# Latent attention of the prompt: values by pairs of heads, alternating between the halves of the array

**Profiler page.** The page is one execution under the profiler, slowest core; times in us unless marked ns, Lnnn a source line. Parts: engine busy times, 40 slices in busy tenths (PEclk is TensorE's granted clock), DMA queues, the critical chain, the costliest instruction groups (busy, mean ns, idle before and its releaser), DMA issues.

```text
span 2954.0 us, 53031 instructions
## 1 busy us (share of the span) xinstructions
PE 2737.9 (93%) x17564; PEld 2528.0 (86%) x17564; DVE 1453.4 (49%) x2602; ACT 936.7 (32%) x2032; POOL 259.6 (9%) x684
## 2 busy tenths in 40 slices
PE   6899989989999999999988999898998999999997
PEld 5876779867789899999988668797777989999997
DVE  5644322244455673755647342213445556647375
ACT  3334322345531331222233332233455123223132
POOL 3100100110000110101001001002000001001010
PEclk8989989999999999999989899899999999999998
DMA  3221113431122222222223102145111322222222
GB/s 122 54 67 32 43 47 89 139 108 50 40 72 76 62 78 65 77 66 75 61 66 66 39 25 64 38 125 172 39 48 40 91 69 65 70 75 75 66 71 77
DMA packets 379120, 206.95 MB, mean 70 GB/s; under 512 B 66694, under 2 KB 368892, under 8 KB 378962
## 3 DMA queue, kind: packets, MB, share of 16 engines
q1 hardware_dynamic: 351842, 185.88, 22.5%
q10 hardware_dynamic: 22528, 10.75, 1.2%
q0 software_dynamic: 4592, 8.35, 0.9%
HBM read 186.53 MB, written 20.56 MB: 70 GB/s over the span
## 4 chain that ended last, share of the span: by engine, by line
PE 84%; DVE 5%; issue 4%; ACT 4%; DVEq 2%; DMA 1%; ACTq 0%; SPq 0%; POOLq 0%; POOL 0%
PE ps L610 22%; PE ps L614 21%; PE ps L611 21%; PE ps L727 2%; PE ps L812 1%; PE ps L783 1%; PE ps L698 1%; PE ps L665 1%; PE ps L725 1%; PE ps L668 1%; PE ps L810 1%; DVE w_lo L1735 1%; PE tp L711 1%; ACT d_s L1362 1%; PE ps L919 1%
## 5 line engine op out<-in xcount | busy, mean ns | idle before, releaser
L610 PE MATMUL ps<-hn_hi,w_hi 128*128 128x328 f32 x2848 | 912.1, 327 | 26.4 <-issue 11.1
L611 PE MATMUL ps<-hn_lo,w_hi 128*128 128x328 f32 x2848 | 885.4, 316 | 0.0
L614 PE MATMUL ps<-hn_hi,w_lo 128*128 128x328 f32 x2848 | 667.9, 316 | 0.0
L1735 DVE TENSOR_TENSOR w_lo<-w_raw,w_hi 128x1024 fp32r<-128x1024 f32 x300 | 367.1, 1224 | 516.5 <-ACT w_hi L1277 512.1
L1277 ACT ACTIVATE w_hi<-w_raw 128x1024 fp32r<-128x1024 f32 x300 | 316.6, 1057 | 863.6 <-PE ps L614 644.5
L610 PEld LDWEIGHTS ps<-hn_hi,w_hi 128*128 128x128 f32 x2848 | 545.1, 191 | 52.1 <-issue 46.3
L611 PEld LDWEIGHTS ps<-hn_lo,w_hi 128*128 128x128 f32 x2848 | 546.2, 192 | 1.9
L614 PEld LDWEIGHTS ps<-hn_hi,w_lo 128*128 128x128 f32 x2848 | 491.1, 191 | 0.0
L610 PE MATMUL ps<-s_hi,w_hi 128*128 128x328 f32 x704 | 221.9, 321 | 18.6 <-DVE w_lo L1735 14.1
L611 PE MATMUL ps<-s_lo,w_hi 128*128 128x328 f32 x704 | 221.4, 320 | 0.0
L614 PE MATMUL ps<-s_hi,w_lo 128*128 128x328 f32 x704 | 167.8, 321 | 0.0
(11 more groups left out here) (347 smaller groups left out, 4097.7 us busy)
## 6 DMA issues: line engine op xcount, KB each, us to landing
w_raw<-in_w_in SPq DMA_DIRECT2D x98, 512.0 KB
w_raw<-in_w_up SPq DMA_DIRECT2D x88, 512.0 KB
w_raw<-in_w_down SPq DMA_DIRECT2D x32, 512.0 KB
out<-tok_out ACTq DMA_DIRECT2D x32, 256.0 KB, 2.3
k_past<-in_cache_a_k SPq DMA_DIRECT2D x16, 512.0 KB, 5.2
v_past<-in_cache_a_v SPq DMA_DIRECT2D x16, 512.0 KB, 3.8
w_raw<-in_w_a_br SPq DMA_DIRECT2D x16, 512.0 KB
w_raw<-in_w_out SPq DMA_DIRECT2D x16, 512.0 KB
```

What stands on the lines that cost most here:

```text
L610: mm(dst[:, c, :], w_hi[:, slot, k, :], x_hi[:, k, cols], start=(k == 0), stop=False)
L611: mm(dst[:, c, :], w_hi[:, slot, k, :], x_lo[:, k, cols], start=False, stop=False)
L614: last = mm(dst[:, c, :], w_lo[:, slot, k, :], x_hi[:, k, cols], start=False, stop=(k == nk - 1))
L1735: tt(w_lo[:, slot], w_raw[:, slot], w_hi[:, slot].bitcast(F32), ALU.subtract).then_inc(w_split[slot], 1)
```

**Timings so far.**

| what | value |
|---|---|
| time, median of 3 runs | 2953.32 us (2951.71 to 2954.91) |
| the profiled execution | 2955.57 us, its span 2954.0 us |
| TensorE (PE) busy | 2737.9 us, 93% of the span |
| VectorE (DVE) busy | 1453.4 us, 49% |
| ScalarE (ACT) busy | 936.7 us, 32% |
| GpSimd (POOL) busy | 259.6 us, 9% |
| mean granted TensorE clock | 0.947 of full speed |
| the chain that ended last | PE 84%, DVE 5%, issue 4%, ACT 4% |

**Computes.**

```python
def mla_attention(q_nope, q_pe, k_nope, k_pe, v, q_pos, k_pos):
    scale = (NOPE_B + ROPE_B) ** -0.5
    k_chunk = k_pos // CHUNK
    def block(qs, pos):
        qn, qp = qs
        s = (jnp.einsum("bqhn,bkhn->bhqk", qn, k_nope)
             + jnp.einsum("bqhe,bke->bhqk", qp, k_pe)).astype(jnp.float32) * scale
        mask = k_chunk[None, :] <= (pos // CHUNK)[:, None]
        p = jax.nn.softmax(jnp.where(mask, s, -jnp.inf), axis=-1)
        return jnp.einsum("bhqk,bkhe->bqhe", p, v).astype(v.dtype)
    return over_query_blocks(block, (q_nope, q_pe), q_pos)
```

**Patch.** Probabilities of three heads are kept in a packed ring: `mla_eT` now holds, per head, the 10 blocks of 128 keys by 128 queries in rows by key tile (`mla_row`), and `mla_eM` the 16 meta keys by 512 queries. The value matmuls of a pair of heads are issued together, after the last step of the pair and behind the score and gate matmuls of the next pair's first step: per head one matmul over the meta keys (512 columns) and one for each key tile (128, 256, 384 and 512 columns), the two heads taking turns and writing PSUM rows 0 to 63 and 64 to 127 of one bank. VectorE copies 128 x 512 to `obT` once a pair. ScalarE copies the transposed blocks of a step to the ring in two or three instructions (the meta keys, then at most two blocks at once), before in two. GpSimd's staging is gone: scores and values read `qbT`, `vb_tok` and `vb_meta` in place.

```diff
-        mla_eT, = run(names["ukT"][0], ("mla_eT", [P, 2, QT + 1, P]))
-        mla_vs, = run(names["mla_eT"][1], ("mla_vs", [P, 2, QT + 1, VB]))
-        mla_qs, = run(names["uk"][0], ("mla_qs", [P, 2, SEQ]))
+        mla_eT, = run(names["o_lat"][0], ("mla_eT", [P, 3, QT * (QT + 1) // 2 * P]))
+        mla_eM = run(names["uk"][0], ("mla_eM0", [META, SEQ]), ("mla_eM1", [META, SEQ]))
+        mla_eM += run(names["mla_eT"][1], ("mla_eM2", [META, SEQ]))
...
-        def mla_out(u):
-            return (ps[:, 3, 0:P], ps[:, 2, 256:256 + P])[u % 2]
+        def mla_block(k, i):
+            return QT * k - k * (k - 1) // 2 + i - k
+        def mla_row(h, k):
+            return mla_eT[:, h % 3, P * mla_block(k, k):P * (mla_block(k, QT - 1) + 1)]
+        def mla_turned(h, i, k0, k1):
+            first, last = mla_block(k0, i), mla_block(k1 - 1, i)
+            return mla_eT[:, h % 3].rearrange("p (b n) -> p b n", n=P)[:, first:last + 1:max(last - first, 1)]
...
 # TensorE
-                def values(i2, u):
-                    hh, i = divmod(u, QT)
-                    step = l * H * QT + i2 * 2 * QT + u
-                    if i == 0:
-                        e.wait_ge(a["vs"], l * H + i2 * 2 + hh + 1)
-                    e.wait_ge(a["pT"], step + 1)
-                    e.wait_ge(a["out_done"], step - 1 if u else step)
-                    if u % QT == 1:
-                        e.wait_ge(a["max"], step + 3)
-                    e.sem_inc(past_wait, 1)
-                    out = mla_out(u)[VB * hh:VB * (hh + 1)]
-                    mm(out, mla_vs[0:META, hh, 0, :], mla_eT[0:META, u % 2, 0, :], start=True, stop=False)
-                    for k in range(i + 1):
-                        last = mm(out, mla_vs[:, hh, 1 + k, :], mla_eT[:, u % 2, 1 + k, :], start=False, stop=(k == i))
+                def values(i2):
+                    e.wait_ge(a["pT"], l * H * QT + (i2 + 1) * 2 * QT)
+                    e.wait_ge(a["out_done"], l * (H // 2) + i2)
+                    e.sem_inc(past_wait, 1)
+                    for k in (None, *reversed(range(QT))):
+                        for hh in range(2):
+                            h = i2 * 2 + hh
+                            v = slice(h * VB, (h + 1) * VB)
+                            out = ps[VB * hh:VB * (hh + 1), 3, (0 if k is None else P * k):SEQ]
+                            if k is None:
+                                mm(out, vb_meta[0:META, v], mla_eM[h % 3][:], start=True, stop=False)
+                            else:
+                                last = mm(out, vb_tok[:, k, v], mla_row(h, k), start=False, stop=(k == 0))
                     last.then_inc(a["out"], 1)
...
+                for g in range(3):
+                    scores(g, first=g < 2)
+                for g in range(H * QT):
+                    if 0 < g < H * QT - 2:
+                        scores(g + 2)
+                    late_part(g)
+                    if g and g % (2 * QT) == 0:
+                        values(g // (2 * QT) - 1)
+                    turn(g)
+                values(H // 2 - 1)
...
 # ScalarE
-                    act(mla_eT[0:META, u % 2, 0, :], tpt[0][0:META, 0, :], ACT.Copy)
-                    act(mla_eT[:, u % 2, 1:2 + i, :], tpt[0][:, 1:2 + i, :], ACT.Copy).then_inc(a["pT"], 1)
+                    last = act(mla_eM[h % 3][:, P * i:P * (i + 1)], tpt[0][0:META, 0, :], ACT.Copy)
+                    for k in range(0, i + 1, 2):
+                        over = min(k + 2, i + 1)
+                        last = act(mla_turned(h, i, k, over), tpt[0][:, 1 + k:1 + over, :], ACT.Copy)
+                    last.then_inc(a["pT"], 1)
...
 # VectorE
-                def outputs(i2, u):
-                    hh, i = divmod(u, QT)
-                    e.wait_ge(a["out"], l * H * QT + i2 * 2 * QT + u + 1)
-                    e.sem_inc(past_wait, 1)
-                    rows = slice(VB * hh, VB * (hh + 1))
-                    copy(one(obT[rows, ds(i2, 1), i * P:(i + 1) * P]), mla_out(u)[rows]).then_inc(a["out_done"], 1)
+                def outputs(i2):
+                    e.wait_ge(a["out"], l * (H // 2) + i2 + 1)
+                    e.sem_inc(past_wait, 1)
+                    copy(obT[:, i2, :], ps[:, 3, 0:SEQ]).then_inc(a["out_done"], 1)
...
 # GpSimd
-                stage_heads("mla", l, slice(0, NOPE + ROPE), qbT, mla_qs, False)
```

More of the change, by code:

```diff
@@ L178, in build @@
         ckv_tok, = run(ZX, ("ckv_tok", [P, len(TILES), KV_LORA + ROPE]))
-        mla_eT, = run(names["ukT"][0], ("mla_eT", [P, 2, QT + 1, P]))
-        mla_vs, = run(names["mla_eT"][1], ("mla_vs", [P, 2, QT + 1, VB]))
-        assert names["mla_vs"][1] <= names["ukT"][1]
-        mla_qs, = run(names["uk"][0], ("mla_qs", [P, 2, SEQ]))
+        mla_eT, = run(names["o_lat"][0], ("mla_eT", [P, 3, QT * (QT + 1) // 2 * P]))
+        mla_eM = run(names["uk"][0], ("mla_eM0", [META, SEQ]), ("mla_eM1", [META, SEQ]))
+        mla_eM += run(names["mla_eT"][1], ("mla_eM2", [META, SEQ]))
+        assert names["mla_eM2"][1] <= names["ukT"][1]
         c_past, kr_past, c_mn = run(ZX, ("c_past", [P, 4, KV_LORA]), ("kr_past", [P, 4, ROPE]), ("c_mn", [P, KV_LORA]))
@@ L290, in build @@
             att[kind] = {n: sem(f"{kind}_{n}") for n in
-                         ("qs", "scores", "max", "exp", "p", "turned", "pT", "out", "out_done")}
-        att["mla"]["vs"] = sem("mla_vs")
+                         ("scores", "max", "exp", "p", "turned", "pT", "out", "out_done")}
+        att["diff"]["qs"] = sem("diff_qs")
         qa_mm, qa_done = sem("qa_mm"), sem("qa_done")
@@ L355, in late_units, with mla_scores @@
             return ((0, 0), (0, 1), (1, 2), (2, 3), (3, 5), (5, 6), (6, 7), (7, 8))[u]
-        def mla_scores(u):
-            return ps[:, 0:3, :].rearrange("p b n -> p (b n)")[:, 512 * (u % 2):512 * (u % 2) + PM]
-        def mla_out(u):
-            return (ps[:, 3, 0:P], ps[:, 2, 256:256 + P])[u % 2]
+        def mla_scores(g):
+            return ps[:, 0:3, :].rearrange("p b n -> p (b n)")[:, 512 * (g % 2):512 * (g % 2) + PM]
+        def mla_block(k, i):
[5 more added lines that the diff above has]
+            return mla_eT[:, h % 3].rearrange("p (b n) -> p b n", n=P)[:, first:last + 1:max(last - first, 1)]
         def gate_place(t):
@@ L683, in mla_prompt, with scores, turn @@
                 a = att["mla"]
-                def scores(i2, u, first=False):
-                    hh, i = divmod(u, QT)
+                rows = slice(0, NOPE + ROPE)
+                def scores(g, first=False):
+                    h, i = divmod(g, QT)
                     n = META + P * (i + 1)
-                    step = l * H * QT + i2 * 2 * QT + u
-                    if i == 0:
[L690 to L693, removed]
+                    e.wait_ge(a["max"], l * H * QT if first else l * H * QT + g - 1)
                     e.sem_inc(past_wait, 1)
-                    rows = slice(0, NOPE + ROPE)
-                    for c, (lo, hi) in enumerate(((0, min(n, 512)), (512, n))):
+                    q = qbT[rows, h, META + P * i:META + P * (i + 1)]
+                    for lo, hi in ((0, min(n, 512)), (512, n)):
                         if lo < hi:
-                            last = mm(mla_scores(u)[:, lo:hi], mla_qs[rows, hh, P * i:P * (i + 1)],
-                                      one(kbT[rows, ds(i2 * 2 + hh, 1), lo:hi]), start=True, stop=True)
+                            last = mm(mla_scores(g)[:, lo:hi], q, kbT[rows, h, lo:hi], start=True, stop=True)
                     last.then_inc(a["scores"], 1)
[L702 to L706, removed]
+                def turn(g):
+                    i = g % QT
+                    e.wait_ge(a["p"], l * H * QT + g + 1)
+                    e.wait_ge(a["pT"], l * H * QT + g)
                     e.sem_inc(past_wait, 1)
-                    p = ms[:, u % 2]
+                    p = ms[:, g % 2]
                     mm(tpt[0][0:META, 0, :], p[:, 0:META], ident, is_transpose=True, start=True, stop=True)
@@ L712, in turn, with late_part @@
                     last.then_inc(a["turned"], 1)
-                def values(i2, u):
-                    hh, i = divmod(u, QT)
-                    step = l * H * QT + i2 * 2 * QT + u
-                    if i == 0:
-                        e.wait_ge(a["vs"], l * H + i2 * 2 + hh + 1)
-                    e.wait_ge(a["pT"], step + 1)
-                    e.wait_ge(a["out_done"], step - 1 if u else step)
-                    if u % QT == 1:
-                        e.wait_ge(a["max"], step + 3)
-                    e.sem_inc(past_wait, 1)
-                    out = mla_out(u)[VB * hh:VB * (hh + 1)]
-                    mm(out, mla_vs[0:META, hh, 0, :], mla_eT[0:META, u % 2, 0, :], start=True, stop=False)
-                    for k in range(i + 1):
-                        last = mm(out, mla_vs[:, hh, 1 + k, :], mla_eT[:, u % 2, 1 + k, :], start=False, stop=(k == i))
+                def values(i2):
+                    e.wait_ge(a["pT"], l * H * QT + (i2 + 1) * 2 * QT)
```

(118 more changed lines are left out.)

**Forecast.** TensorE was taken to bound the latent attention: about 19 us a layer less value work, minus 5 us for gaps, gives 14 us net, 28 us for two layers. Predicted 2925 us, range 2906 to 2944.

**Effect.** The edit saved 1.4% of the run time.

The changed kernel takes 2912.35 us (median of 4 runs, 2909.28 to 2913.43) against 2953.37 us for the kernel before: a ratio of 0.986, 95% interval 0.9842 to 0.9877, or 41.0 us less. The profiled execution of the changed kernel has a span of 2910.0 us, 44.0 us under that of before.

A forecast was written before the change was run, and what follows sets the result against it.

The forecast's parts named there:

- The mechanism: Latent attention: same columns in 5 value matmuls a head instead of 14, consecutive ones writing different array halves and overlapping.
- the overlap: Value matmuls in different array halves run together: about 14.3 us for eight heads instead of 28.6 us in series.
- 14.3 us of value work a layer: Latent attention, TensorE: eight heads' value matmuls cost about 14.3 us if the halves overlap, 28.6 us in series.
- values in series: Eight heads' value matmuls without overlap: 28 records of 128 columns a head at 0.128 us, 28.6 us.
- Value work on TensorE: Latent attention: value work takes 33.6 us a layer before; TensorE should lose about 19 us a layer.
- Gaps: Latent attention: new waits and steps emptied of values leave TensorE idle at times; 5 us a layer taken off.
- the wait for the copies of a pair: Values wait four times a layer for the last copy of a pair, about 1 us each.
- the loop that it named second: Maximum, exponential, scaling and transpose: without values, a step of about 2 us leaves TensorE nearly as short, opening gaps.
- the rest of TensorE's work: TensorE matmuls other than the values: no change in their cost entered the sum; no size given.
- Staging of GpSimd: Latent attention: GpSimd's staging copies vanish but lie off the path; no gain counted.
- The way to slower: Steps bound by the loop, granted clock falling in gaps, batches in series before transposes: about 2965 us; slower 0.05.

**Why the prediction was right.**

It forecast 2925 us, 2906 to 2944, and the kernel took 2912.35 us: the way and the range held, the gain was 41.0 us where 28 were forecast. The mechanism held too; 8.5 us of the gain came where the prediction expected none and are luck; without them the time would still have lain in the range.

**The main cause is that value matmuls of two heads, written to different halves of the array in turn, run at the same time.** The batch of a pair's values takes 3.31 us on TensorE; with the same ten matmuls issued head by head, so that neighbours share a half, it takes 6.56 us, and the kernel 2935.89 us in place of 2912.35: 23.5 us of the 41.0. The latent attention itself, both layers together, took 244.0 us before, 234.8 with the heads in turn and 208.6 as changed, so of the 35.5 us that it gained 26.2 are the overlap's, near 8 x 3.25 = 26.0. With the matmuls cut into blocks of 128 columns the same exchange cost the kernel 17.5 us (2917.72 against 2935.17) for batches of 3.34 and 6.62 us; whole kernels also differ by what happens outside this attention. The prediction had taken the overlap from the row halves in the score matmuls of the differential attention: 0.87 us for four records of 400 columns, against 1.6 in series. At the 0.11 us per 128 columns that key tiles and transposes took, the series price is 1.4, still far above 0.87. Its 14.3 us of value work a layer came out as 4 x 3.31 = 13.2. The Trainium skill, page "TensorEngine Tiling (Array Packing)", section "Tiling Modes", states that different tiles can execute weight loads and matmuls in parallel; the 3.31 against 6.56 us agree, for f32 matmuls in column halves.

**The second cause is the gathering itself, and most of it was lost again in gaps.** In series a pair's values still fell from 8.34 us (eight visits between gate products and transposes) to 6.56 in one visit, 1.8 us times 8 pairs, about 14 us. The prediction put values in series at 28.6 us a layer after 33.6 before, 5 us less; it was 7.1 less. But with the heads in turn the latent attention gained only 9.2 us, as TensorE's idle time in it grew by 11.6. That 9.2 is no firm size either: with narrow blocks in turn it was 3.2 (240.8 us), in the slowest of that kernel's runs. The kernels in series were 17 us faster than the kernel before, and the greater part of that lies outside this attention (10.6 us in the trace with wide matmuls, 8.0 with narrow ones). On TensorE neither width over the key tiles nor the count of matmuls matters: with 11 matmuls a head in place of 5 the batch takes 6.62 us in series and 3.34 alternating. What was saved is a price of some 0.14 us for each uninterrupted run of value records of one kind (meta keys or key tiles), of which a head has two in series in place of eight. The Trainium skill, page "TensorEngine Tiling (Array Packing)", section "Tiling Modes", says that a change of tiling mode drains TensorE. The eight visits a pair in place of one fit that, but no run here shows what the 0.14 us are made of.

**Value work on TensorE: sized well.** The prediction had 33.6 us a layer before; the four kinds of step (one to four key tiles: 0.72, 0.91, 1.16 and 1.38 us), eight of each, make 33.4. It forecast 19 us less, and 20.1 was measured.

**Gaps: right in kind and size.** 5 us a layer were taken off for new waits. TensorE's idle time in the latent attention grew from 12.1 to 18.2 us in layer 0 and to 17.8 in layer 1. It is not the wait for the copies of a pair, which the prediction put at four of 1 us (2.3 us in all, and 2.0 us of the same wait stood there before), but the loop that it named second (maximum, exponential, scaling, transpose): in layer 0 transposes waited 15 times, 7.2 us, for the scaled probabilities, once and 0.9 us before. With the values gone from the steps TensorE is often ahead of that loop.

**The mis-sized term: the rest of TensorE's work, left as it was.** The sum held all other matmuls at their old cost. Inside the latent attention TensorE's busy time fell by 24.9 and 22.3 us, not by 20.1, so it gained 18.85 and 16.62 us, 35.5 together against 28. In layer 0 the granted clock rose from 0.91 to 0.94; in layer 1 it stayed at 0.91, and the gain was 2.2 us smaller. And of the 44.0 us between the two profiled executions 8.5 came outside the latent attention, where TensorE, VectorE and ScalarE run the same instructions. The largest piece is the differential attention of layer 0, from its first score matmul to its last output transpose (after the span its length, then TensorE's busy time; the granted clock is third from the end). The kernel before:

```profile
617.31:834.58 217.27, 200.75 (x1202) 167.28 (x1203) 105.08 (x327) 108.13 (x328) 12.12 (x18) 0.95 0.15 41
```

The changed kernel:

```profile
596.44:807.33 210.89, 194.69 (x1203) 161.74 (x1204) 105.41 (x327) 108.29 (x328) 12.28 (x18) 0.98 0.16 42
```

6.4 us less for the same work, 6.1 of it in TensorE's busy time, at a granted clock of 0.98 in place of 0.95 of full speed. Busy time times clock is the same in both, 191 us.

**Staging of GpSimd: off the path of the latent attention, as forecast.** With the staging alone taken out of the kernel before, it took 2949.53 us, a ratio of 0.9983 (0.9971 to 0.9996), and the latent attention took no less, 246.7 us in both layers against 244.0. The few us that the kernel gained are of the size by which untouched stretches differ.

**The way to slower did not come.** It needed three things at once: steps bound by the loop, a lower granted clock, and batches in series. The batches were not in series; the granted clock in the latent attention did not fall (0.94 and 0.91 after, 0.91 before); only the loop took a part, some 6 us a layer. Even with the batches in series the kernel stayed 17 us faster than before.

**What to carry to other kernels.**

Where matmuls use 64 columns of the array, look at which half each neighbour writes: here two streams of such work in turns cost what one costs (3.31 against 3.28 us), and making both ready at once (a buffer that holds a pair's operands) is what the change had to pay for. Small products spread between other work have a price of coming and going that a sum by columns does not show; here it was some 0.14 us each time. Read it from the first record to the start of the next work, and gather them. After such a cut ask which loop is next: here the transposes began to wait for VectorE, which took back most of what the gathering had saved. And compare the changed stage itself in the traces, not whole kernels alone: the 17 us that the kernels in series kept looked like the 14 us of the gathering, and were not.

**What the runs showed of the hardware beyond what was expected.**

The same instructions took different times in different kernels, and what differed with them was the granted clock. The stretch of the differential attention shown above, untouched by every edit, took 217.27 us at 0.95, 210.89 at 0.98, and with heads in turn

```profile
610.01:824.25 214.24, 197.90 (x1203) 164.50 (x1204) 105.33 (x327) 108.34 (x328) 12.17 (x18) 0.96 0.15 41
```

214.24 at 0.96. And within one execution, that with the staging alone taken out, the latent attention took 127.70 us in layer 0 at a granted clock of 0.86 and 118.98 in layer 1 at 0.93. So a stretch that an edit does not touch can differ by 3 to 9 us by where spells of the lower clock fall; what places them was not found. Differences of a few us between two variants, as the 5.4 between wide and narrow blocks, are not to be read as the cost of the edit.

The second thing: with f32, where each matmul is two records, alternation by whole matmuls was enough for a factor of 1.98, weight loads included: as such a batch began, two records of 512 columns were under way at once, and head by head one. 20 loads a head hid nearly as well as 8 (0.03 us more a batch alternating).
